# Routing of a two-block kernel: the second top-16 search over 50 pairs instead of 256, a threshold decode, and the first row fetch moved behind GpSimd's last low part

## What was changed

The candidates are the 50 pairs, laid one after the other by i (16, 8, 5, 4, 3, 2, 2, 2 and 8 times 1), built by seven additions. All eight heads go through the maxima and replacements of the search in one step. The position is decoded with `is_ge` against the starts of the rows instead of shift, mask and `is_equal`: the sum of per-row steps gives 256 times the column and the first index together, and adding and subtracting a large constant splits them. Intermediate values lie in PSUM (`banks[7]`). TensorE's count ahead of each transpose goes from 29 to 22 (the end of units 21 and 42), ScalarE's ahead of each exponential from 21 to 15 and behind it from 8 to 7 (the end of units 14 and 36). No fetch comes before unit 51, behind the last low part that GpSimd makes in this stage.

```diff
-    GATHERS.setdefault(_u - 5, []).append(_g)
+    GATHERS.setdefault(max(_u - 5, REP_AT), []).append(_g)
...
+BEST_OF = [16 // (i + 1) for i in range(16)]
+NBEST = sum(BEST_OF)
+BEST_BLOCKS = [(0, 1, 16), (1, 1, 8), (2, 1, 5), (3, 1, 4), (4, 1, 3), (5, 3, 2), (8, 8, 1)]
+TO_256 = 1.5 * 2.0 ** 31
...
             def routing(b):
-                for _ in range(29):
+                for _ in range(22):
                     yield
                 e.wait_ge(s["rt_dve"], 4 * b + 2)
...
             def routing(b):
-                for _ in range(21):
+                for _ in range(15):
                     yield
                 e.wait_ge(s["rt_dve"], 4 * b + 1)
                 act(bex, bex, ACT.Exp).then_inc(s["rt_act"], 1)
                 side.marks.add("exp")
                 yield
-                for _ in range(8):
+                for _ in range(7):
                     yield
...
-                own(tt(t4(cand, 8, 16), vv[:, :, 0, :].unsqueeze(3).to_broadcast(shape),
-                       v2p.unsqueeze(2).to_broadcast(shape), ALU.add))
+                own(ts(step, iv[:, :, 0, :], -1.0, None, ALU.mult))
+                at = 0
+                c50, w50 = (t3(z[:, 0:8 * NBEST], 8) for z in (cand, candw))
+                for i, n, w in BEST_BLOCKS:
+                    shape = [P, 8, n, w]
+                    own(tt(c50[:, :, at:at + n * w].rearrange("p h (n w) -> p h n w", n=n),
+                           vv[:, :, 0, i:i + n].unsqueeze(3).to_broadcast(shape),
+                           v2p[:, :, 0:w].unsqueeze(2).to_broadcast(shape), ALU.add))
+                    at += n * w
+                again()
+                own(tt(step[:, :, 1:16], step[:, :, 1:16], iv[:, :, 0, 0:15], ALU.add))
+                again()
+                own(tt(pay, step, K_("steps16").unsqueeze(1).to_broadcast([P, 8, 16]), ALU.add))
                 yield
                 bv = t3(best, 8)
-                pu = t3(posu[:, 0:128], 8).bitcast(U32)
-                yield from top16(t3(cand, 8), t3(candw, 8), bv, pu, 8, 4)
-                pall = posu[:, 0:128].bitcast(U32)
-                again()
-                ts(posu[:, 128:256].bitcast(U32), pall, 4, None, ALU.logical_shift_right)
-                own(ts(posu[:, 256:384].bitcast(U32), pall, 15, None, ALU.bitwise_and))
-                again()
-                own(e.tensor_copy(posf, posu[:, 128:384].bitcast(U32)))
+                pu = t3(posu[:, 0:P], 8).bitcast(U32)
+                yield from top16(c50, w50, bv, pu, 8, 8, True)
+                again()
+                p256 = posu[:, P:2 * P]
+                own(ts(p256, posu[:, 0:P].bitcast(U32), 256.0, None, ALU.mult))
                 tt(t3(bex, 8), bv, bv[:, :, 0:1].to_broadcast([P, 8, 16]), ALU.subtract).then_inc(s["rt_dve"], 1)
                 yield
...
                         own(tt(t4(banks[g][:, :], 2, 16), ps[:, 2 * g:2 * g + 2, :].unsqueeze(3).to_broadcast(part),
-                               banks[7][:, 0:16].unsqueeze(1).unsqueeze(1).to_broadcast(part), ALU.is_equal))
+                               ref, ALU.is_equal if q else ALU.is_ge))
...
-                    own(e.tensor_reduce(t3(sel_i[q], 8), t4(oh2, 8, 16), AX, ALU.add))
+                    own(e.tensor_reduce(t3(sel_i[1] if q else both16, 8), t4(oh2, 8, 16), AX, ALU.add))
+                    if q == 0:
+                        again()
+                        own(ts(split, both16, -TO_256, None, ALU.add))
+                        again()
+                        own(stt(sel_i[0], split, TO_256, both16, ALU.add, ALU.subtract))
+                        own(stt(posf[:, 0:P], split, TO_256, p256, ALU.add, ALU.add))
                     yield
```

More of the change, by code:

```diff
@@ L79 @@
     ("ident", 128), ("g_mix", 8), ("g_ffn", 8), ("g_mix2", 8), ("g_x2", 8), ("g_mem2", 8), ("g_ffn2", 8),
-    ("iota", 128), ("iota16", 16),
+    ("iota", 128), ("iota16", 16), ("first16", 16), ("steps16", 16),
     ("cfw", 66), ("cfb", 22), ("pick", NG),
@@ L232, in build @@
         keep = sb("keep", NKEEP)
-        sb("gap2", 40)
+        sb("gap2", 8)
         xres = sb("xres", 2048)
@@ L2163, in hgrn, with top16 @@
                 yield
-            def top16(src, work, vals, idxs, n, per):
+            def top16(src, work, vals, idxs, n, per, joined=False):
                 again()
@@ L2170, in top16 @@
                         own(ins)
-                    if j % per == per - 1:
+                    if j % per == per - 1 and not joined:
                         yield
@@ L2192, in top16 @@
                         own(ins)
-                    if j % (per // 2) == per // 2 - 1:
+                    if j % (per // 2) == per // 2 - 1 and not (joined and j == n - 1):
                         yield
@@ L2204, in routing @@
                 iv = idxf.rearrange("p (h q a) -> p h q a", h=8, q=2)
-                shape = [P, 8, 16, 16]
                 v2p = t3(banks[7][:, 16:16 + P], 8)
+                split = banks[7][:, 176:176 + P]
+                step = t3(banks[7][:, 304:304 + P], 8)
+                pay = t3(posf[:, P:2 * P], 8)
                 own(e.tensor_copy(v2p, vv[:, :, 1, :]))
                 again()
-                own(tt(t4(cand, 8, 16), vv[:, :, 0, :].unsqueeze(3).to_broadcast(shape),
-                       v2p.unsqueeze(2).to_broadcast(shape), ALU.add))
+                own(ts(step, iv[:, :, 0, :], -1.0, None, ALU.mult))
@@ L2222, in routing @@
                 yield
+                part = [P, 2, 16, 16]
+                both16 = scw[:, 400:400 + P]
                 for q in range(2):
-                    ps = t3(posf[:, q * P:(q + 1) * P], 8)
-                    part = [P, 2, 16, 16]
+                    ps = t3(posf[:, 0:P] if q else p256, 8)
+                    ref = (banks[7][:, 144:160], banks[7][:, 0:16])[q].unsqueeze(1).unsqueeze(1).to_broadcast(part)
+                    worth = iv[:, :, 1, :] if q else pay
                     again()
@@ L2232, in routing @@
                         own(tt(t4(oh2[:, g * 512:(g + 1) * 512], 2, 16), t4(banks[g][:, :], 2, 16),
-                               iv[:, 2 * g:2 * g + 2, q, :].unsqueeze(2).to_broadcast(part), ALU.mult))
+                               worth[:, 2 * g:2 * g + 2, :].unsqueeze(2).to_broadcast(part), ALU.mult))
                     yield
                     again()
-                    own(e.tensor_reduce(t3(sel_i[q], 8), t4(oh2, 8, 16), AX, ALU.add))
+                    own(e.tensor_reduce(t3(sel_i[1] if q else both16, 8), t4(oh2, 8, 16), AX, ALU.add))
[5 more added lines that the diff above has]
+                        own(stt(posf[:, 0:P], split, TO_256, p256, ALU.add, ALU.add))
                     yield
@@ L2244, in routing @@
                    ).then_inc(s["rt_dve"], 1)
-                for _ in range(3):
+                for _ in range(4):
                     yield
@@ L2743, in dve_program @@
             own(e.tensor_copy(banks[7][:, 0:16], K_("iota16")))
+            own(e.tensor_copy(banks[7][:, 144:160], K_("first16")))
             own(e.tensor_copy(t3(iota_b[:, :], P), K_("iota").unsqueeze(2).to_broadcast([P, P, 2])))
@@ L3065, in shape_constants @@
         "hmask": causal & (i[:, None] // 32 == i[None, :] // 32), "causal": causal, "sel": sel.reshape(4, 512),
-        "iota": np.broadcast_to(np.arange(P), (P, P)), "iota16": np.broadcast_to(np.arange(16), (P, 16)),
+        "iota": np.broadcast_to(np.arange(P), (P, P)), "iota16": np.broadcast_to(np.arange(16) * 256, (P, 16)),
+        "first16": np.broadcast_to(np.cumsum([0] + BEST_OF[:-1]) * 256, (P, 16)),
+        "steps16": np.broadcast_to(np.array([0] + BEST_OF[:-1]) * -256, (P, 16)),
         "reset": np.broadcast_to(np.arange(1024) % 32 != 0, (P, 1024)),
```

## The program it belongs to

```python
v1, i1 = lax.top_k(sc[..., 0, :], PEER_TOPK)
v2, i2 = lax.top_k(sc[..., 1, :], PEER_TOPK)
cand = (v1[..., :, None] + v2[..., None, :]).reshape(B, S, PEER_HEADS, PEER_TOPK * PEER_TOPK)
cidx = (i1[..., :, None] * PEER_N_KEYS + i2[..., None, :]).reshape(B, S, PEER_HEADS, PEER_TOPK * PEER_TOPK)
best, pos = lax.top_k(cand, PEER_TOPK)
idx = jnp.take_along_axis(cidx, pos, axis=-1)
gates = jax.nn.softmax(best, axis=-1)
```

## The kernel as it stood

| | |
|---|---|
| time before, median of 3 (lowest, highest) | 1374.41 us (1372.89, 1374.51) |
| the profiled execution: its time, its span | 1372.75 us, 1370.7 us |
| TensorE matmul busy | 1349.7 us, 98% |
| VectorE busy | 1046.6 us, 76% |
| ScalarE busy | 772.2 us, 56% |
| GpSimd busy | 290.4 us, 21% |
| VectorE idle until block 0 was transposed | 14.9 us, once, up to about 336.8 us |
| granted TensorE clock, 235 to 430 us | 1.00 |

### One profiled run, no edit

How to read it: one execution, slowest core, us unless ns; L and a number is a source line. 1 busy time by engine, 2 the same in 40 slices (tenths; PEclk the granted TensorE clock), 3 DMA queues, 4 the chain that set the end, 5 groups by cost and what they waited for, 6 DMA issues and landing times.

```text
span 1370.7 us, 25384 instructions
## 1 busy us (share of the span) xinstructions
PE 1349.7 (98%) x10067; PEld 1267.6 (92%) x10067; DVE 1046.6 (76%) x1848; ACT 772.2 (56%) x1271; POOL 290.4 (21%) x176
## 2 busy tenths in 40 slices
PE   9999999999999999999999999999999999999997
PEld 7989989999989999999999999999998798899986
DVE  5556575595998999999999888987887664777754
ACT  5675645556575555554444456555677654655543
POOL 6000000298973222220000033320132000100001
PEclk9999999999999999999999999999999999999999
DMA  7443366465669877775555589987443543555552
GB/s 249 139 138 124 124 200 207 145 203 195 198 213 331 289 251 244 255 258 183 186 186 185 195 317 361 343 303 246 146 149 108 183 150 115 177 186 185 186 192 104
DMA packets 76581, 279.17 MB, mean 204 GB/s; under 512 B 8496, under 2 KB 8752, under 8 KB 76208
## 3 DMA queue, kind: packets, MB, share of 16 engines
q1 hardware_dynamic: 67104, 243.73, 53.5%
q0 software_dynamic: 9216, 33.56, 6.5%
q10 hardware_dynamic: 144, 0.26, 0.0%
HBM read 276.47 MB, written 1.05 MB: 202 GB/s over the span
## 4 chain that ended last, share of the span: by engine, by line
PE 83%; DVE 9%; ACT 4%; issue 1%; POOL 1%; DMA 0%; SPq 0%; POOLq 0%; DVEq 0%; ACTq 0%
PE bank L489 82%; ACT A L1269 2%; DVE wlo L1906 2%; DVE A L1906 1%; ACT whi L1269 1%; PE bank L498 1%; ACT L1269 1%; DVE A L2175 1%; DVE A L2189 1%; DVE A L2190 1%; DVE A L2182 0%; DVE A L2168 0%; DMA raw<-in_w_in_t 0%; DVE bank L1906 0%; POOL wlo L2859 0%
## 5 line engine op out<-in xcount | busy, mean ns | idle before, releaser
L489 PE MATMUL bank<-hT,whi 128*128 128x256 f32 (+2 forms) x4140 | 996.5, 323 | 5.0 <-POOL wlo L2859 2.9
L489 PE MATMUL bank<-hT,wlo 128*128 128x224 f32 (+1 forms) x2952 | 798.9, 271 | 0.0
L489 PEld LDWEIGHTS bank<-hT,whi 128*128 128x128 f32 x4140 | 695.1, 189 | 34.5 <-POOL wlo L2859 4.3
L1906 DVE TENSOR_TENSOR wlo<-raw,whi 128x1024 fp32r<-128x1024 f32 (+1 forms) x386 | 472.1, 1224 | 216.4 <-ACT whi L1269 214.9
L1269 ACT ACTIVATE whi<-raw 128x1024 fp32r<-128x1024 f32 (+1 forms) x450 | 472.6, 1052 | 259.0 <-PE bank L489 250.6
L489 PEld LDWEIGHTS bank<-hT,wlo 128*128 128x128 f32 x2952 | 561.6, 190 | 0.0
L2859 POOL TENSOR_TENSOR wlo<-raw,whi 128x1024 fp32r<-128x1024 f32 x62 | 148.4, 2398 | 111.4 <-ACT whi L1269 108.8
L1269 ACT ACTIVATE A<-bank 128x224 f32<-128x224 f32 (+3 forms) x233 | 99.7, 432 | 122.2 <-PE bank L489 112.5
L1269 ACT ACTIVATE first_cut<-bank 128x224 fp32r<-128x224 f32 x126 | 45.0, 357 | 144.2 <-PE bank L489 144.2
L2875 POOL DMA_INDIRECT A<-in_v,small x32 | 50.8, 1588 | 286.9 <-DVE A L1902 174.0
L2875 POOL DMA_INDIRECT A<-in_utab,small x32 | 52.6, 1644 | 132.1 <-DVE A L1909 130.5
(11 more groups left out here) (187 smaller groups left out, 1437.0 us busy)
## 6 DMA issues: line engine op xcount, KB each, us to landing
raw<-in_u SPq DMA_DIRECT2D x128, 512.0 KB, 4.3
raw<-in_v SPq DMA_DIRECT2D x128, 512.0 KB, 4.5
raw<-in_w_up SPq DMA_DIRECT2D x44, 512.0 KB, 4.1
raw<-in_w_down SPq DMA_DIRECT2D x22, 512.0 KB, 4.2
raw<-in_w_in_t SPq DMA_DIRECT2D x17, 512.0 KB, 4.2
raw<-in_w_in_g SPq DMA_DIRECT2D x16, 512.0 KB, 3.7
raw<-in_w_out SPq DMA_DIRECT2D x16, 512.0 KB, 4.4
raw<-in_w_pq SPq DMA_DIRECT2D x16, 512.0 KB, 4.2
```

The lines of the kernel that those rows point to most:

```text
L489: return e.matmul(o, l, r, start=st, stop=sp_, skip_group_check=True)
L1906: return e.tensor_tensor(o, a, b, op)
```

## Forecast, written ahead of the run

TensorE was taken to bound the u stage, with at most its 2.7 us idle to win. 1374.4 - 2.0 + 3.8 = 1376.2 us, put at 1375.8 us, range 1371.9 to 1378.8.

## Measured

Run time stayed within half a per cent, up by 0.14%.

| | us |
|---|---|
| before, median of 22 (lowest, highest) | 1372.78 (1372.28, 1374.55) |
| after, median of 22 (lowest, highest) | 1374.68 (1373.27, 1377.41) |
| ratio, 95% interval | 1.0014 [1.0008, 1.0020] |
| profiled execution after: time, span | 1373.9, 1371.9 |

A forecast was written before the change was run, and what follows sets the result against it.

The forecast's parts named there:

- The starting value: Time of the kernel before the change, from which the forecast's sum starts: 1374.4 us.
- its sum, before a rounding down: 1374.4 - 2.0 + 3.8 = 1376.2 us, then put at 1375.8 since single locks and short searches may come out better.
- The meeting at the exponential: Block 1's second exponential, unit 36: ScalarE comes at 359.6 us, VectorE's difference ends at 363.4, so ScalarE waits 3.8 us.
- the second search: VectorE's search in block 1: at 50 elements its 40 search steps save some 8.5 us.
- the candidates: VectorE's making of the candidates, ahead of the difference: saves 0.4 us.
- the decoding ahead of the difference: VectorE's decoding before the second exponential's input is ready: saves up to 3 us.
- The straight line: MAX8 time on VectorE by size: 0.41 us at 256 elements, 0.28 at 128, so 1.07 ns an element, carried to 50.
- the forecast's way to a clear loss: Searches of 50 cost as much as of 128: difference 3.4 us later, 1379.6 us; slower by over 0.2% had chance 0.24.
- what that wait costs: ScalarE's wait at the second exponential, with GpSimd and TensorE waiting behind it: 3.8 us added to the time.
- the transposes: TensorE's transposes of block 1, unit 42: come at about 380 us, when VectorE is just done; no cost in the sum.
- The gain: About 2.0 of TensorE's 2.7 us idle won back, by moved fetch, routing finished before VectorE's low parts, and table loads.
- the earlier table loads: Table loads of the second exponential no longer come just ahead of the last low parts; part of the 2.0 us.

## Looking back

### Why the prediction was right, and where its terms were off

The forecast was 1375.8 us, with no change beyond 0.2% as the likeliest; measured were 1374.68 us and a loss of 1.9 us (0.14%), inside the range.

**The starting value was 1.6 us too high.** The forecast started from 1374.4 us, the median of three executions; over 22 the median is 1372.78. As a difference it stood for a loss of 1.4 us (its sum, before a rounding down, for 1.8), against 1.9 measured. In the absolute time the high start and the small loss partly cancel, so the difference is the fairer test.

**Main cause.** The change lets ScalarE and TensorE come to block 1's results earlier than VectorE can have them. VectorE's difference (the scores less their maximum, the input of the second exponential) moved up by 28.0 us (its end from 391.01 to 363.03), ScalarE's place by 31.65 (391.07 to 359.42); VectorE's normalised gates were ready at 380.42, when TensorE had already waited 1.4 us. The two waits cost TensorE 2.0 + 1.4 = 3.4 us, and the change wins 2.0 elsewhere (2.7 to 0.7 us), which leaves 1.4 of the 1.9 us lost. With ScalarE's place for block 1 moved two units later and TensorE's three, and nothing else changed, TensorE's two new waits vanish and the kernel takes 1370.28 us, 2.4 us less than before the change; with all places where they were, 1370.05 us, 2.7 us less.

**What bounds.** The forecast said that TensorE bounds this stage and that no more than its 2.7 us of waits could be won. The best of these kernels, the changed one with all places where they were, has 0.6 us of waits left there, 2.1 less, and took 2.7 us less: that is up to the bound, and by its interval of 1.4 to 3.8 us not clearly beyond it.

**The meeting at the exponential.** The forecast had ScalarE there at 359.6 us and the difference ending at 363.4; it was 359.42 and 363.03. The terms that gave 363.4 held as well: 8.5 us for the second search (8.6 measured), 0.4 for the candidates (2.3 to 1.8 us, 0.5), up to 3 for the decoding ahead of the difference (3.4 to 0.4 us, 3.0). The straight line through 412 ns at 256 elements and 275 at 128 gives 192 ns at 50; the rows have 198. With that the forecast's way to a clear loss, searches of 50 as dear as those of 128, fell. One of these sizes came out for a reason that the forecast did not give: the decoding took 0.4 us only because GpSimd, behind the waiting ScalarE, stood idle. With the two places of block 1 moved later GpSimd was at work, one operation of this stretch took 1.74 us instead of 0.23, and the difference ended at 364.33.

**Mis-sized: what that wait costs.** The sum put the whole 3.8 us between ScalarE's arrival and the end of the difference on TensorE's path. ScalarE's table load of 1.28 us ran inside the wait, so it was idle 2.4 us, and TensorE waited 2.0. The size was off by almost half.

**Mis-sized the other way: the transposes.** The forecast had TensorE arrive at about 380 us when VectorE is just done, at no cost. VectorE was done at 380.42, as forecast, but TensorE came at about 379.0 and waited 1.4 us. With the first wait smaller, TensorE is earlier at the second: with only the exponential moved two units later, TensorE came at 376.4, this wait grew to 4.3 us and the kernel took 1376.40 us; with only the transposes moved three units later, the 2.0 us stayed and it took 1373.08. The two errors cancelled: 3.8 + 0 forecast, 2.0 + 1.4 measured. That is not chance alone, since TensorE leaves the transposes only when VectorE's results are there, wherever it has waited before; but the forecast did not argue so.

**The gain, and what it was put down to.** The forecast had 2.0 us won, by the moved fetch, the shorter routing and the earlier table loads; 2.0 us of idle time went: the waits of before, 2.7 us, shrank to 0.7 in the changed kernel. But it isn't the sum of separate parts, as the steps of that sum would have it. The fetch moved alone, in the kernel before, left the time at 1372.49 against 1372.64 us: TensorE's wait behind GpSimd fell by 1.2 us and the one behind VectorE rose by 1.0. So the fetch alone pays nothing. The shorter routing without the moved fetch was not run, so how the 2.0 us divide between the two is not shown. That the table loads should no longer come just ahead of the last low part was not needed: in the changed kernel with all places where they were they still do, and this low part is ready in time.

**What stays open.** The profiled executions differ by 4.1 - 2.7 = 1.4 us of idle time in this stage and by 1.2 us of span, the medians by 1.9 us. With the two places of block 1 moved later, idle time is 3.4 us less than in the changed kernel and the median 4.4. The executions after the change also spread more (4.1 us against 2.3). A fall of the clock behind the 2.0 us wait, which the profile of the kernel with only the transposes moved has and that of the changed kernel has not, would explain it in some executions; of those only the mean clock is known, and it does not tell them apart, so this is argued and not shown.

### What to carry to other kernels

Where several engines meet at places set by counting steps, shortening one engine's work moves no meeting place; shift a place by no more than that engine's chain has moved, and work out each place for every repetition, since the counts add up. Here the places moved by 6 units for block 0 and by 12 and 13 for block 1. VectorE's second block could start only 6 units earlier (15.9 us), and with its own savings its difference came 28.0 us earlier, or 10.7 units of 2.62 us, and its normalised gates 31.0 us (411.42 to 380.42), or 11.8 units. Add up the waits one after the other along the engine that bounds: a wait that falls at the first place comes back at the next. And a stall with two engines close behind each other is not won by freeing one of them: with the fetch moved alone, the time stayed at 1372.49 us.

### What the runs showed of the hardware

**VectorE's small operations wait for GpSimd's long one.** The changed kernel's normalisation, 128x128 with both inputs in SBUF, took 1.47 us where another of its shape took 0.28. GpSimd's timeline of the changed kernel; then that of the one with only the transposes moved, with VectorE's row; then both engines in the kernel before:

```profile
377.90 2.37 POOL L2883 TENSOR_TENSOR wlo<-raw,whi 128x1024 fp32r<-128x1024 f32 x1
```

```profile
369.30 11.93 POOL L2883 TENSOR_TENSOR wlo<-raw,whi 128x1024 fp32r<-128x1024 f32 x5 [2.32 <-ACT whi L1273]
...
378.90 2.47 DVE L1910 TENSOR_TENSOR A<-A 128x128 f32<-128x128 f32 x1
```

```profile
388.26 2.40 POOL L2859 TENSOR_TENSOR wlo<-raw,whi 128x1024 fp32r<-128x1024 f32 x1 [0.23 <-ACT whi L1269]
388.29 2.52 DVE L2220 CAST A<-A 128x256 f32<-128x256 uint32 x1
```

In the first GpSimd's operation ends at 380.27 and VectorE's at 380.42; in the second, five operations in 11.93 us put one end at 378.84 and the next at 381.23, and VectorE's ends at 381.37. In the third, VectorE's conversion begins 0.03 us behind GpSimd's operation and ends 0.15 us behind its end; it was in the decoding, so part of what the change saved there was such a wait. The product with 256 ahead of the difference took 0.23 us with GpSimd idle (361.6 to 364.65 us in the changed kernel) and, with both places of block 1 later, 1.74 us with GpSimd at work. By the two durations, 1.47 and 0.28, an estimated 1.2 of the 1.4 us at the transposes are this wait. The Trainium skill, page "SBUF — State Buffer", section "Who interferes with whom", has the rule: a VectorE instruction with two SBUF inputs, or in a two-port mode, contends with a GpSimd instruction that reads SBUF, and the one that comes second blocks. The trace agrees at the two normalisations, with two SBUF inputs, at 1.47 and 2.47 us. The product and the conversion, at 1.74 and 2.52 us, have one input; whether they ran in a two-port mode, no run here shows.

**A wait of 2.0 us can be followed by the low clock, and need not be.** Behind it the kernel with only the transposes moved had a granted clock of 0.57 of the full 2.4 GHz over 364 to 368 us, that is mostly its lower level of 1.2 GHz: its 448-column matmuls took about 0.60 us instead of 0.38, as in the first row below, from that kernel, and the second, from the changed one. The changed kernel, behind a wait as long, stayed at 1.00. The Trainium skill, page "TensorE: Matmul & The Clock Gate", Part 1, names these two levels and says that activity opens the gate; the trace agrees on the levels, and TensorE had been busy without a gap for over 40 us before either wait. What decides between the two cases stays open.

```profile
364.77 0.61 PE L493 MATMUL bank<-hT,whi 128*128 128x448 f32 x1
```

```profile
364.82 0.38 PE L493 MATMUL bank<-hT,whi 128*128 128x448 f32 x1
```

**A table load doesn't wait for the data.** In the changed kernel it ran at 359.42 us at once, 3.6 us before its exponential had its input at 363.03, and ScalarE was idle for only 2.4 of them: the load hides 1.28 us of such a wait.
